# Dilated attention: query and key tiles projected first, attention between and behind the halves of the value tiles and the out chunks

**Profiler page.** One profiled execution on the slowest core, in us unless ns is written; L12 is line 12 of the kernel. 1 busy time (PEld: TensorE's weight loads), 2 busy tenths in 40 slices (PEclk: granted clock), 3 DMA queues, 4 the chain that ended last, 5 costly groups with the idle time before them and its releaser, 6 DMA issues.

```text
span 1677.7 us, 30052 instructions
## 1 busy us (share of the span) xinstructions
PE 1612.0 (96%) x11794; PEld 1435.0 (86%) x11794; DVE 1166.4 (70%) x1346; ACT 962.9 (57%) x1256; POOL 26.5 (2%) x37
## 2 busy tenths in 40 slices
PE   7999999999989999999999999999899999999997
PEld 6988999899879999899799998998678888888885
DVE  5677666644557666786755455867559888999885
ACT  6566455555565555754543445634357777777774
POOL 0000000000000000100000000200000000000000
PEclk9999999999999999999999999999889999999999
DMA  7535555434325555442345553631339999999993
GB/s 267 187 113 180 196 179 196 151 151 176 126 77 201 182 193 179 151 156 77 126 164 188 188 187 126 185 117 60 152 125 375 346 343 364 359 358 357 349 361 119
DMA packets 48225, 339.15 MB, mean 202 GB/s; under 512 B 5776, under 2 KB 5952, under 8 KB 8192
## 3 DMA queue, kind: packets, MB, share of 16 engines
q1 hardware_dynamic: 46064, 330.94, 53.4%
q0 software_dynamic: 2064, 6.83, 1.4%
HBM read 336.66 MB, written 1.10 MB: 201 GB/s over the span
## 4 chain that ended last, share of the span: by engine, by line
PE 53%; DVE 4%; ACT 3%; issue 1%; ACTq 0%; DVEq 0%
PE PS L1557 16%; PE PS L826 8%; PE PS L1575 8%; PE PS L1628 8%; PE PS L1645 4%; PE PS L1213 2%; PE PS L1512 1%; PE PS L1587 1%; DVE MWL L2463 1%; DVE ARENA L2846 1%; PE PS L1540 1%; PE PS L903 1%; ACT MWH L1785 1%; PE PS L1527 0%; ACT HN L1721 0%
## 5 line engine op out<-in xcount | busy, mean ns | idle before, releaser
L3050 DVE TENSOR_TENSOR EWL<-W,EWH 128x2048 fp32r<-128x2048 f32 x144 | 329.1, 2290 | 44.3 <-ACT EWH L2258 44.3
L2258 ACT ACTIVATE EWH<-W 128x2048 fp32r<-128x2048 f32 x144 | 276.2, 1919 | 67.5 <-PE PS L1575 36.7
L1628 PE MATMUL PS<-HTH,WH 128*128 128x256 f32 x1056 | 298.1, 282 | 5.3 <-DVE HTL L2435 5.3
L2458 DVE TENSOR_TENSOR WL<-W,WH 128x2048 fp32r<-128x2048 f32 x99 | 226.3, 2289 | 103.0 <-ACT WH L1767 102.0
L1628 PE MATMUL PS<-HTH,WL 128*128 128x256 f32 x1056 | 297.8, 282 | 0.0
L1628 PE MATMUL PS<-HTL,WH 128*128 128x256 f32 x1056 | 297.6, 282 | 0.0
L2463 DVE TENSOR_TENSOR MWL<-W,MWH 128x1024 fp32r<-128x1024 f32 x138 | 173.1, 1259 | 127.3 <-ACT MWH L1785 124.9
L1785 ACT ACTIVATE MWH<-W 128x1024 fp32r<-128x1024 f32 x138 | 144.7, 1055 | 167.8 <-PE PS L826 167.7
L1767 ACT ACTIVATE WH<-W 128x2048 fp32r<-128x2048 f32 x99 | 189.3, 1915 | 60.2 <-PE PS L1628 32.7
L1628 PEld LDWEIGHTS PS<-HTH,WH 128*128 128x128 f32 x1056 | 199.9, 189 | 7.0 <-issue 5.9
L1628 PEld LDWEIGHTS PS<-HTL,WH 128*128 128x128 f32 x1056 | 200.0, 189 | 1.0
(11 more groups left out here) (331 smaller groups left out, 2804.9 us busy)
## 6 DMA issues: line engine op xcount, KB each, us to landing
W<-in_weights SPq DMA_DIRECT2D x312, 1024.0 KB, 5.0
ARENA<-rows_m POOLq DMA_DIRECT2D x8, 192.0 KB, 5.4
ARENA<-rows_m POOLq DMA_DIRECT2D x2, 768.0 KB, 10.3
CS<-in_consts POOLq DMA_DIRECT2D x3, 403.0 KB, 4.3
X<-in_x SPq DMA_DIRECT2D x2, 512.0 KB, 3.6
out<-X SPq DMA_DIRECT2D x1, 1024.0 KB, 4.0
PR<-in_params SPq DMA_DIRECT2D x1, 830.0 KB, 7.7
CS<-in_consts POOLq DMA_DIRECT2D x2, 403.5 KB, 4.3
```

The lines of the kernel that those rows point to most:

```text
L1628: ins = mm(PS[b][:, c * 256:(c + 1) * 256], wt[:, sl, o:o + P], ht[:, kk, :], start=(kk == 0 and n == 0), stop=(kk == KC - 1 and n == 2))
L2258: A(EWH[tile % SPLIT][:, :], tile_ap(w0 + tile), ACT.Copy).then_inc(sem("moe_hi"), 1)
L2458: TT(WL[:, j % SPLIT, :], tile_ap(t), WH[:, j % SPLIT, :].bitcast(F32), SUB).then_inc(lo_done, 2)
L3050: TT(EWL[tile % SPLIT][:, :], tile_ap(w0 + tile), EWH[tile % SPLIT][:, :].bitcast(F32), SUB).then_inc(sem("moe_lo"), 1)
```

**Timings so far.**

| what | value |
|---|---|
| time of the profiled execution | 1679.47 us |
| its span | 1677.7 us |
| granted TensorE clock over the span | 0.988 |
| TensorE busy | 1612.0 us (96%) |
| VectorE busy | 1166.4 us (70%) |
| ScalarE busy | 962.9 us (57%) |
| TensorE busy from 375 to 440 us (projections), clock | 65.00 of 65.00 us, 1.00 |
| TensorE busy from 448.5 to 476 us (attention), clock | 23.32 of 27.50 us, 0.94 |
| one scaling of a query or key tile, VectorE | 0.75 us |
| exponentials of one head, ScalarE | 0.61 + 0.92 us, with two reads of sums of 0.19 us |

**Computes.**

```python
def dilated_branch(q, k, v, dilation, wc):
    # query t attends t - dilation*m, m = 0..wc: a causal mask that differs by group
    ...
    s = jnp.where(valid, s, -jnp.inf)
    lse = jax.nn.logsumexp(s, axis=-1)
    p = jnp.exp(s - lse[..., None])
    o = jnp.einsum('brhnqk,brhnkd->brhnqd', p.astype(vb.dtype), vb)
    ...
    return o, lse

def odd_mixer(h, w_in, q_gain, k_gain, w_out):
    B, S, _ = h.shape                                   # 1, 256, 1024
    z = (h @ w_in).reshape(B, S, DIL_GROUPS, 3, DIL_HEADS, DIL_DH)   # 3 groups, 4 heads of 128
    q = rmsnorm(z[:, :, :, 0], q_gain)
    k = rmsnorm(z[:, :, :, 1], k_gain)
    v = z[:, :, :, 2]
    outs, lses = [], []
    for g, (window, dilation) in enumerate(DIL_PATTERNS):   # (128,1), (512,4), (2048,16)
        o_g, lse_g = dilated_branch(q[:, :, g], k[:, :, g], v[:, :, g], dilation, window // dilation)
        outs.append(o_g)
        lses.append(lse_g)
    wts = jax.nn.softmax(jnp.stack(lses, axis=0), axis=0)
    o = jnp.sum(wts[..., None].astype(v.dtype) * jnp.stack(outs, axis=0), axis=0)
    return o.reshape(B, S, ODD_MIX) @ w_out
```

**Change tried.** Query and key tiles of all groups come first (tiles 0 to 11), the value tiles last (12 to 17). Scores, transposes and values of the heads are put between and behind the halves of tiles 12 to 17 and the first two out chunks. The transposed probabilities get four buffers in place of two. The output is divided and transposed in two pairs of heads. The projected tiles use banks 0 to 3, then 0 and 1. Helpers that only served the old order are removed (not shown).

```diff
@@ -43,6 +43,7 @@
+OD_SEQ = [("qk", g, j) for g in range(3) for j in range(4)] + [("v", g, j) for j in range(2) for g in range(3)]
@@ -335,20 +318,23 @@
         plan_y("ev", BASE["ev_out"] + EV_OUT - 1)
 
     def plan_odd():
-        t0 = BASE["od_in"]
-        rot = Rot([0, 1, 2, 3, 4, 5, 6, 7])
+        tiles, rot = Rot([0, 1, 2, 3]), Rot([4, 5, 6, 7])
+        for J, name in enumerate(OD_SEQ):
+            if J == 12:
+                tiles = Rot([0, 1])
+            tiles(("od", *name), BASE["od_in"] + J)
+        for k in range(12):
+            rot(("od", "ss", k))
+        rot = Rot([2, 3, 4, 5, 6, 7])
+        for what, h in (("s", 0), ("s", 1), ("t", 0), ("s", 2), ("t", 1), ("s", 3), ("t", 2)):
+            for g in range(3):
+                rot(("od", what, h, g))
+        for n in range(NT):
+            plan(("od", "o", n), 5 + n)
         for g in range(3):
-            for j in range(4):
-                rot(("od", "qk", g, j), t0 + 6 * g + j)
-                if j:
-                    rot(("od", "ss", g, j - 1))
-            rot(("od", "v", g, 0), t0 + 6 * g + 4)
-            rot(("od", "ss", g, 3))
-            rot(("od", "v", g, 1), t0 + 6 * g + 5)
-        for n in range(NT):
-            plan(("od", "o", n), n)
-        plan_attn("od", 4, 3, 1, Rot([2, 3, 4, 5, 6, 7]))
-        plan_out_t("od", 4, Rot([4, 5, 6, 7]))
+            plan(("od", "t", 3, g), 2 + g)
+        for j in range(2):
+            plan(("od", "oT", j), 7)
         plan_y("od", BASE["od_out"] + OD_OUT - 1)
 
     GD_STEPS = 5
@@ -522,7 +508,7 @@
-    od.PT = a(2 * 1152).rearrange("p (u g k) -> p u g k", u=2, g=3)
+    od.PT = a(4 * 1152).rearrange("p (u g k) -> p u g k", u=4, g=3)
@@ -1136,40 +1086,82 @@
             out_last_tile("ev", EV_OUT, (6, 7))
 
         def odd():
-            t0 = BASE["od_in"]
             pe.wait_ge(s_late, 16 * LATE)
-            for g in range(3):
-                for j in range(4):
-                    in_channel("od", 6 * g + j, ("od", "qk", g, j))
-                    if j:
-                        sums(("od", "ss", g, j - 1), od.SQ[:, (j - 1) % 2, :], "od_sq", 4 * g + j, ones)
-                in_token("od", 6 * g + 4, ("od", "v", g, 0))
-                sums(("od", "ss", g, 3), od.SQ[:, 1, :], "od_sq", 4 * g + 4, ones)
-                in_token("od", 6 * g + 5, ("od", "v", g, 1))
-            for g in range(3):
-                for j in range(4):
-                    await_free_of(pe, ("od", "qk", g, j))
-                for j in range(2):
-                    await_free_of(pe, ("od", "v", g, j))
-
-            def scores(bk, h, g):
-                q, k = od.QK[:, g, h // 2, h % 2, :], od.QK[:, g, 2 + h // 2, h % 2, :]
-                mm(bk[:, 0:P], q[:, 0:P], k[:, 0:P], start=True, stop=True)
-                return mm(bk[:, P:P + 256], q[:, P:256], k[:, 0:256], start=True, stop=True)
-
-            def values(o, h, g, n, kt, first, last):
-                b = 0 if n == 0 else 1 + kt
-                return mm(o, od.PT[:, h % 2, g, b * P:(b + 1) * P], od.V[:, g, kt, h * P:(h + 1) * P], start=first, stop=last)
-
-            attn("od", 4, 3, 1, scores, od.EX, values, 128)
+
+            def tile_half(J, hf):
+
+                (in_channel_half if J < 12 else in_token_half)("od", J, ("od", *OD_SEQ[J]), hf)
+
+            def sums_of(k):
+
+                sums(("od", "ss", k), od.SQ[:, k % 2, :], "od_sq", k + 1, ones)
+
+            def scores(h):
+
+                if h == 0:
+                    for b in range(4):
+                        await_free_of(pe, ("od", "qk", 2, b))
+                for g in range(3):
+                    key = ("od", "s", h, g)
+                    claim(pe, key)
+                    q, k = od.QK[:, g, h // 2, h % 2, :], od.QK[:, g, 2 + h // 2, h % 2, :]
+                    mm(bank(key)[:, 0:P], q[:, 0:P], k[:, 0:P], start=True, stop=True)
+                    done(mm(bank(key)[:, P:P + 256], q[:, P:256], k[:, 0:256], start=True, stop=True), key)
+
+            def turn(h):
+
+                pe.wait_ge(sem("od_e"), h + 1)
+                for g in range(3):
+                    key = ("od", "t", h, g)
+                    claim(pe, key)
+                    for b in range(3):
+                        ins = pe.transpose(bank(key)[:, b * P:(b + 1) * P], od.EX[:, h % 2, g, b * P:(b + 1) * P], ident)
+                    done(ins, key)
+
+            def values(h):
+
+                for g in range(3):
+                    await_free_of(pe, ("od", "t", h, g))
+                    await_free_of(pe, ("od", "v", g, h // 2))
+                for n in range(NT):
+                    key = ("od", "o", n)
+                    if h == 0:
+                        claim(pe, key)
+                    for g in range(3):
+                        for kt in range(n + 1):
+                            b = n + kt
+                            ins = mm(bank(key)[:, h * P:(h + 1) * P], od.PT[:, h, g, b * P:(b + 1) * P], od.V[:, g, kt, h * P:(h + 1) * P],
+                                     start=(g == 0 and kt == 0), stop=(g == 2 and kt == n))
+                    if h == 1 and n == NT - 1:
+                        ins.then_inc(sem("od_pair"), 1)
+                    if h == 3:
+                        done(ins, key)
+
+            def first_turned():
+
+                pe.wait_ge(sem("od_hn"), 1)
+                transposed("od", 0, (0, 1))
+
+            between = {12: [(sums_of, 11)], 13: [(scores, 1)], 14: [(scores, 2)], 15: [(scores, 3)], 16: [(values, 0)], 17: [(first_turned,)]}
+            behind = {12: [(scores, 0)], 13: [(turn, 0)], 14: [(turn, 1)], 15: [(turn, 2)], 16: [(values, 1), (turn, 3)]}
+            for J in range(OD_IN):
+                tile_half(J, 0)
+                for f, *a in between.get(J, ()):
+                    f(*a)
+                tile_half(J, 1)
+                for f, *a in behind.get(J, ()):
+                    f(*a)
+                if 1 <= J < 12:
+                    sums_of(J - 1)
+            await_free_of(pe, ("od", "oT", 0))
+            out_chunk("od", 0, 0, first=True)
+            values(2)
+            values(3)
+            out_chunk("od", 1, 1)
             for t in range(NT):
                 await_free_of(pe, ("od", "o", t))
-            for j in range(2):
-                transposed("od", j, (2 * j, 2 * j + 1))
-            for j in range(2):
-                await_free_of(pe, ("od", "oT", j))
-            out_chunk("od", 0, 0, first=True)
-            out_chunk("od", 1, 1)
+            transposed("od", 1, (2, 3))
+            await_free_of(pe, ("od", "oT", 1))
             out_last_tile("od", OD_OUT, (2, 3))
 
         def mixer2(m, l):
@@ -1989,40 +1954,85 @@
 
         def odd():
             fd = feed(2)
+
+            def next_tile(J):
+
+                await_full(act, ("od", *OD_SEQ[J]))
+                fd(2 * J + 4)
+
+            def square_of(k):
+
+                if k >= 2:
+                    await_full(act, ("od", "ss", k - 2))
+                squares(bank(("od", *OD_SEQ[k]))[:, :], od.SQ[:, k % 2, :], "od_sq")
+
+            def scale_of(k):
+
+                if k >= 2:
+                    await_free_of(act, ("od", *OD_SEQ[k - 2]))
+                rsqrt(("od", "ss", k), od.RS[:, k % 2, :], "od_rs", 1.0 / 128)
+
+            def exps(h):
+
+                act.wait_ge(sem("od_mx"), h + 1)
+                if h >= 2:
+                    for g in range(3):
+                        await_full(act, ("od", "t", h - 2, g))
+                for n, sl in enumerate((slice(0, P), slice(P, 384))):
+                    j = 2 * h + n
+                    ins = A(od.EX[:, h % 2, :, sl], od.SM[:, h % 2, :, sl], ACT.Exp, bias=st_mx[:, j:j + 1], accum_out=st_sum[:, j:j + 1])
+                ins.then_inc(sem("od_e"), 1)
+
+            def turned(h):
+
+                for g in range(3):
+                    key = ("od", "t", h, g)
+                    await_full(act, key)
+                    release(A(od.PT[:, h, g, :], bank(key)[:, 0:384], ACT.Copy), key)
+
+            def values_in(J):
+
+                _, g, j = OD_SEQ[J]
+                copy_half(od.V[:, g], ("od", *OD_SEQ[J]), j)
+
             fd(3)
-            k = 0
-            for g in range(3):
-                for j in range(4):
-                    key = ("od", "qk", g, j)
-                    await_full(act, key)
-                    fd(2 * (6 * g + j) + 4)
-                    if k >= 2:
-                        await_full(act, ("od", "ss", (k - 2) // 4, (k - 2) % 4))
-                    squares(bank(key)[:, :], od.SQ[:, k % 2, :], "od_sq")
-                    if j:
-                        od_scale(k - 1)
-                    fd(2 * (6 * g + j) + 5)
-                    k += 1
-                for j in range(2):
-                    await_full(act, ("od", "v", g, j))
-                    if (g, j) != (2, 1):
-                        fd(2 * (6 * g + 4 + j) + 4)
-                    copy_half(od.V[:, g], ("od", "v", g, j), j)
-                    if j == 0:
```

(188 more changed lines are left out.)

**Predicted.** TensorE was taken to bound the kernel (96% busy). Waits of 14.1 us in place of 9.1 made it 5 us slower, 1685, and returning slow clock 1687 us; 8 in 10 between 1680 and 1692.

**After the run.** Change in run time: +0.94%.

The changed kernel takes 1697.83 us (median of 9 runs, 1692.45 to 1703.63) against 1682.92 us of the kernel before (9 runs, 1679.25 to 1686.19). The ratio is 1.0094, 95% interval 1.008 to 1.0107: slower by 0.9%. The profiled run has a span of 1693.5 us, 15.8 us more than before, at a granted clock of 0.983 in place of 0.988. The work is the same (11794 matmuls in both).

The account below looks back on a forecast made before the run.

Parts of the forecast that it names:

- the 9.1 us lost in the old attention: Between last projection matmul and out projection, 30.2 us: 9.1 us idle or slow TensorE time, all that interleaving can win.
- Four new waits of 3.4, 2.3, 3.0 and 3.7 us: TensorE waits, from in-order queues, ahead of scores of head 0, transposes of head 0, scores of head 2, first output transposes.
- the old last one of 1.6 us: Wait of the last output transposes, said to stay at 1.6 us as in the kernel before.
- the second: Transposes behind softmax 0: rounding, split, softmax and exponentials take 7.2 us against 4.9 us of TensorE work, a 2.3 us wait.
- these were all: The listed waits in the attention together make 14.1 us in place of 9.1, 5 us slower; no other wait was counted.
- the slow clock comes back once or twice: Old 9.1 us hold about 2 us of slow clock; four waits of 2 to 4 us bring it back: 1685 becomes 1687.
- halves 29 and 31 were split in time: Case of not slower: VectorE splits these rounded halves in time, second and third wait fall away, 1680 us.

**Why the prediction was wrong in size.**

The kernel became slower by 0.9% (ratio 1.0094, 1.008 to 1.0107), where 1687 us, 0.4% slower, was the forecast and 1692 us the upper end of the range. Of the 10.8 us between 1687 and 1697.83 us, 2.9 lie in the kernel before, whose median over nine runs is 1682.92 us and not the 1680 us that the forecast started from; the rest is the change itself, 14.9 us where 7 were forecast.

The main cause is shown. TensorE waits six times inside the odd mixer, for 15.5 us in place of 6.7 us, because splits and roundings stand ahead of attention steps in the in-order queues of VectorE and ScalarE; and TensorE's clock drops to half for a time behind five of these waits. With the attention steps moved ahead of those splits and roundings, and TensorE's program untouched, the kernel took 1674.88 us, and the stage from the first odd projection matmul to the FFN 22.8 us less. With the queues left as they were but the waits filled with 105 matmuls, the granted clock up to the last out chunks was 1.00, and the stage took 8.9 us less. The balance against the kernel before: 8.8 us more of waits, 0.35 us more in the norm (its second wait 0.90 against 0.55 us), and the rest of the 16.3 us, 7.2 us, for the clock, which agrees with 8.9 us less the 1.7 us or so that the kernel before loses to its own slow stretch (there nine transposes and eight score matmuls took 4.0 us, against 2.3 us at full clock).

- *That interleaving can win at most the 9.1 us lost in the old attention.* Nothing speaks against it: with the queues reordered it won 6.5 us. But of the 9.1 us only 8.4 are found again in the trace, 6.7 as waits and 1.7 as slow clock.
- *Four new waits of 3.4, 2.3, 3.0 and 3.7 us, and the old last one of 1.6 us.* Right: 3.35, 2.23, 2.93, 3.53 and 1.41 us. (The five terms add up to 14.0 us, not 14.1, and the pieces given for the second to 7.0, not 7.2; neither matters to the outcome.) Each was found by following which half a split waits for and what stands behind that split. The Trainium skill, "PSUM — Partial Sum Buffer", section "Engine vs sequencer instructions", says that the queues of ScalarE and VectorE are strict FIFO; the trace agrees: VectorE idled 9.35 us for a rounded half, the last 4.9 us of them with complete scores to be masked behind it.
- *That these were all.* Wrong by one: the out chunks claim banks 0 to 3, and bank 1 held value tile 17, which ScalarE copied only behind the rounding of half 38. That wait took 2.02 us. The question that found the others, who must leave a bank and what stands ahead of it, would have found it: a rounding of 1.06 us and a copy of 0.58 us with hand-overs.
- *That the slow clock comes back once or twice, for 2 us more.* This is the step that failed most: the price of the clock was mis-sized by a factor of four. It came back five times, once behind each wait of 2.02 us and more (0.50 and 0.73 in the 8 us from 422; 0.57, 0.67, 0.67 and 0.57 in later stretches of 4 us), for 8.9 us: 2.8 us behind the first and 1.4 to 1.7 us behind each of the others. The trace of before had shown the pattern: there a wait of 2.44 us ended at 455.14, and the clock was 0.62 from 456 to 460. The forecast saw one slow stretch there and carried it over as a lump, and not as a price for each wait of that size. By that pattern the four waits of over 2 us that it had foreseen, at about 1.7 us each, would have made the forecast some 5 us higher. In the trace the stage grew by 16.3 us, 9.3 more than the 7 forecast: 6.9 for the clock, 2.0 for the missed wait, 0.35 in the norm and 0.7 for the 9.1 us taken too high, less 0.6 by which the five foreseen waits came out shorter.
- *That the change would cost nothing if halves 29 and 31 were split in time.* They were not: the waits that hang on them took 2.23 and 2.93 us. With softmax and exponentials placed ahead of these halves both waits were gone, and the kernel was faster than before.

The Trainium skill, "TensorE: Matmul & The Clock Gate", section "What's actually happening", says that the default state of the clock is the throttled one and that activity releases it. The trace agrees for this stage: the clock fell behind idle time and not behind any kind of work, and 105 matmuls put into that idle time held it at 1.00 up to the last out chunks.

**What to carry to other kernels.**

Interleaving on the engine that sets the pace is only half a change: on every other engine, what the pacing engine asks for next must stand ahead of preparatory work that waits for the pacing engine itself. Before such a change, list for each new wait the instruction that ends it and everything ahead of that instruction in its queue, bank claims of the next phase among them. Price a wait of TensorE with the slow stretch that the trace shows behind its like: here 15.5 us of waits cost about 24 us. Take that as a price with a spread, since the same wait is not followed by the same slow stretch in each run.

**What was not expected of the hardware.**

Short waits cost clock. Waits of 2.02, 2.23, 2.93, 3.35 and 3.53 us in a stage otherwise busy were each followed by a stretch that ran in part at 1.2 GHz in place of 2.4 GHz (granted clock 0.50 to 0.73 over 4 us).

The length of the wait alone does not decide it, and no run here shows what does. In the last stage of the kernel before, a wait of 2.02 us ends at 1661.59 and the clock is 1.00 over the next 4 us; in the changed kernel the same place (2.01 us, at 1676.22) has 0.65. In the norm behind the odd mixer the waits are 1.27, 0.90 and 1.76 us both in the changed kernel, where the clock stays at 1.00, and in the kernel with the first wait removed, where it was 0.57 from 510 to 514 us; with the waits filled it fell there behind waits of 1.27 and 0.85 us.

The stretch behind the same wait differs between runs too: behind the wait of 3.53 us the clock was 0.67 from 478 to 482 us in the changed kernel, and 0.50 with the first wait removed. The changed kernel spreads over 11.2 us in 9 runs, against 6.9 us before, and its times go with the clock: the two runs with a clock of 0.986 and 0.987 over the span took 1692 and 1693 us, the three with 0.980 or 0.981 took 1699 to 1704 us. Useless matmuls in the waits made the kernel 0.45% faster (ratios to the kernel before of 1.0049 against 1.0094).
